# A float32 decoder layer on eight cores: the up projection computed by feature, the down projection's halves on separate columns

### What is the reference?

```python
def conv_ffn(h, w_up, conv_w, conv_b, w_down):
    S = h.shape[1]
    u = h @ w_up
    up = jnp.pad(u, ((0, 0), (CONV_WIDTH - 1, 0), (0, 0)))
    c = conv_b
    for j in range(CONV_WIDTH):
        c = c + conv_w[j] * up[:, j:j + S]
    gate, val = jnp.split(c, 2, axis=-1)
    return (jax.nn.gelu(gate, approximate=False) * val) @ w_down
...
    x = x + rms_norm(merged @ w_out[l], post_mix_norm[l])
    h = rms_norm(x, pre_ffn_norm[l])
    x = x + rms_norm(conv_ffn(h, w_up[l], conv_w[l], conv_b[l], w_down[l]), post_ffn_norm[l])
```

### What was edited?

Up: neither of its units is split any more. The weights become the stationary operand, in 128x128 tiles of plain float32, and the 66 tokens move, so that the result comes out by feature and the four transposes of a pair go. The norm of a token, until now a scale per partition in ACT's copy, is broadcast by a small matmul (`rs2_b`) and multiplied in by DVE. Both halves of `h2T` are copied by ACT, and nothing is split into `act_hi` and `act_lo`. Down: weights and activation are plain float32 too; the two feature tiles of a unit write to two halves of the partitions (`OWN * f`), which the same `fold` adds at the end. The ACT and DVE steps that split the activation go.

```diff
-FILLS = [(n, i) for n, (name, u) in enumerate(UNITS) if name != "D" and not (name in HALVES and u % 2 == 0)
+FILLS = [(n, i) for n, (name, u) in enumerate(UNITS) if name not in ("U", "D") and not (name in HALVES and u % 2 == 0)
...
-    return UNITS[n][0] == "U" and UNITS[n][1] % 2 == 1
+    return UNITS[n][0] in ("U", "D")
...
-UP_AFTER = {(AT["U", 2 * u + 2] if u < PAIRS - 1 else AT["D", PAIRS - 1 - DOWN_LAG]): u for u in range(PAIRS)}
+UP_AFTER = {AT["U", 2 * u + 1]: u for u in range(PAIRS)}
 CLOSE = AT["BA", 0]
 GELU_AFTER = {n + 1: u for n, u in UP_AFTER.items()}
-DOWN_AFTER = {n + 2: u for n, u in UP_AFTER.items()}
...
-        h2_whole = place("h2_whole", [P, 4, QN])
+        h2T = place("h2T", [P, KC, QN])
+        diag2, rs2_b = place("diag2", [QN, QN]), place("rs2_b", [P, QN])
...
-                        dst = h2_whole[:, :, :] if half else act_hi[:, 0:4, :]
-                        tell(act.activation(dst, per_query(4 + half, 4), ACT.Copy), h2_hi)
+                        tell(act.activation(h2T[:, 4 * half:4 * half + 4, :], per_query(4 + half, 4), ACT.Copy), h2_copied)
...
-                if name == "U" and i % 2:
-                    u = i // 2
-                    act.wait_ge(unit_done, done(n))
-                    act.wait_ge(rs2_ready, 1)
-                    if u >= 2:
-                        act.wait_ge(ut_done, u - 1)
-                    tell(act.activation(u_sb[u % 2][:, :], fill, ACT.Copy, scale=rs2[:, :]), fill_read["act"])
...
-                if n in DOWN_AFTER:
-                    u = DOWN_AFTER[n]
-                    act.wait_ge(a_ready, 2 * u + 2)
-                    if u >= DOWN_LAG:
-                        act.wait_ge(unit_done, done(AT["D", u - DOWN_LAG]))
-                    tell(act.activation(a_hl[u % DOWN_LAG][:, :, 0:OWN], a_raw[u % 2][:, :, :], ACT.Copy), a_hi)
...
-                    dve.wait_ge(h2_hi, 1)
-                    tell(dve.tensor_tensor(act_lo[:, 0:4, :], per_query(4, 4), act_hi[:, 0:4, :].bitcast(F32), ALU.subtract),
-                         h2_split)
                     tell(dve.scalar_tensor_tensor(x2[:, :], m_a[:, :], rs[:, 0:1], x2[:, :], ALU.mult, ALU.add), x2_ready)
                     low_until(AT["U", 2])
                     dve.wait_ge(x2_sq, 1)
                     root(ss[:, 2:3], var[0:QN, 0:1], DM)
-                    tell(dve.tensor_tensor(rs2[:, :], rs2[:, :], c("halo")[0:QN, :], ALU.mult), rs2_ready)
+                    tell(dve.tensor_scalar(diag2[:, :], ident[0:QN, 0:QN], rs2[:, :], c("halo")[0:QN, :], ALU.mult, ALU.mult), rs2_ready)
...
+                    if u >= DOWN_LAG:
+                        dve.wait_ge(unit_done, done(AT["D", u - DOWN_LAG]))
                     for j in range(2):
                         b = 4 * u + 2 + j
-                        tell(dve.scalar_tensor_tensor(a_raw[u % 2][:, j, :], cv[u % 2][:, 2 + j, :], conv[:, 3, b:b + 1],
+                        tell(dve.scalar_tensor_tensor(a_raw[u % DOWN_LAG][:, j, :], cv[u % 2][:, 2 + j, :], conv[:, 3, b:b + 1],
                                                       ge[u % 2][:, j, :], ALU.add, ALU.mult), a_ready)
                 if n in UP_AFTER:
 
                     u = UP_AFTER[n]
-                    four, v, src = slice(4 * u, 4 * u + 4), cv[u % 2], per_query(3 + u % 2, 4)
-                    dve.wait_ge(ut_done, u + 1)
+                    four, v, src = slice(4 * u, 4 * u + 4), cv[u % 2], us[u % 2]
+                    if u == 0:
+                        dve.wait_ge(rs2_bcast, 1)
+                        run(dve.tensor_copy(rs2_b[:, :], ps[:, 0, 0:QN]))
+                    dve.wait_ge(unit_done, done(n))
+                    tell(dve.tensor_tensor(src[:, :, :], per_query(3 + u % 2, 4), bc(rs2_b[:, :], 4), ALU.mult), u_read)
...
-                if n in DOWN_AFTER:
-                    u = DOWN_AFTER[n]
-                    dve.wait_ge(a_hi, u + 1)
-                    tell(dve.tensor_tensor(a_hl[u % DOWN_LAG][:, :, OWN:], a_raw[u % 2][:, :, :], a_hl[u % DOWN_LAG][:, :, 0:OWN].bitcast(F32),
-                                           ALU.subtract), a_split)
-                if n >= AT["G", 0] and n + 1 not in UP_AFTER and n != AT["BH", 0]:
+                if n >= AT["G", 0] and n != AT["BH", 0]:
                     low_until(split_ahead(n))
...
-                elif name == "U" and half:
-
-                    pe.wait_ge(h2_hi, 2)
-                    for k in range(4):
-                        ins = pe.matmul(ps[0:QN, bank_of(*FILLS[q]), :], h2_whole[:, k, :], raw[SLOT[n]][:, 512 * k:512 * k + 512],
-                                        start=False, stop=k == 3)
-                    ins.then_inc(unit_done, 1)
-                    return
-                elif name == "U":
-                    pe.wait_ge(h2_split, 1)
...
+            def up_unit(n, i):
+
+                u, half = i // 2, i % 2
+                split_weights(n)
+                if i == 0:
+                    pe.wait_ge(h2_copied, 2)
+                if half == 0 and u >= 2:
+                    pe.wait_ge(u_read, u - 1)
+                dst = per_query(3 + u % 2, 4)
+                for k in range(4):
+                    for f in range(4):
+                        at = 512 * k + P * f
+                        ins = pe.matmul(dst[:, f, :], raw[SLOT[n]][:, at:at + P], h2T[:, 4 * half + k, :],
+                                        start=half == 0 and k == 0 and f == 0, stop=half == 1 and k == 3,
+                                        skip_group_check=True)
+                ins.then_inc(unit_done, 1)
+
             def down_unit(n, i):
 
 
                 split_weights(n)
-                pe.wait_ge(a_split, i + 1)
+                pe.wait_ge(a_ready, 2 * i + 2)
+                w = raw[SLOT[n]][:, :].rearrange("p (f c) -> p f c", f=2)
                 for half in range(2):
                     for f in range(2):
-                        a = a_hl[i % DOWN_LAG][:, f, :]
-                        opens, closes = i == 0 and f == 0, i == PAIRS - 1 and f == 1
-                        hi, lo = weights(n, 2, f, slice(512 * half, 512 * half + 512))
-                        if opens:
-                            pe.matmul(ps[:, 6 + half, :], a, hi, start=True, stop=False, skip_group_check=True)
-                        ins = pe.matmul(ps[0:OWN, 6 + half, :], a[:, 0:OWN], lo, start=False, stop=False, skip_group_check=True)
-                        if not opens:
-                            ins = pe.matmul(ps[:, 6 + half, :], a, hi, start=False, stop=closes, skip_group_check=True)
+                        ins = pe.matmul(ps[OWN * f:OWN * (f + 1), 6 + half, :], a_raw[i % DOWN_LAG][:, f, :],
+                                        w[:, f, 512 * half:512 * half + 512], start=i == 0, stop=i == PAIRS - 1)
...
-                if n in UP_AFTER:
-                    u = UP_AFTER[n]
-                    q = FILLS.index((AT["U", 2 * u + 1], 0))
-                    pe.wait_ge(fill_read["act"], read(q))
-                    if u >= 2:
-                        pe.wait_ge(conv_done, u - 1)
-                    else:
-                        pe.wait_ge(h2_split, 1)
-                    turn(per_query(3 + u % 2, 4), u_sb[u % 2], 4).then_inc(ut_done, 1)
+                if n == AT["U", 0]:
+                    pe.wait_ge(rs2_ready, 1)
+                    pe.matmul(ps[:, 0, 0:QN], ones[0:QN, :], diag2[:, :], start=True, stop=True).then_inc(rs2_bcast, 1)
```

More of the change, by code:

```diff
@@ L293, in build @@
         ge = [place(f"ge{i}", [P, 2, OWN], F32, hg_at + KB + 512 * i) for i in range(2)]
-        a_raw = [place(f"a_raw{i}", [P, 2, OWN], F32, hg_at + 2 * KB + 512 * i) for i in range(2)]
-        a_hl = [place(f"a_hl{i}", [P, 2, 2 * OWN], F32R, hg_at + 3 * KB + KB * i) for i in range(DOWN_LAG)]
+        a_raw = [place(f"a_raw{i}", [P, 2, OWN], F32, hg_at + 2 * KB + 512 * i) for i in range(DOWN_LAG)]
         both = place("both", [P, DM], F32, table_at)
         junk = place("junk", [QN, DM], F32, hg_at + 9 * KB)
-        u_sb = [place(f"u_sb{i}", [QN, 512], F32, hg_at + 9 * KB + 2 * KB * i) for i in range(2)]
+        us = [place(f"us{i}", [P, 4, QN], F32, hg_at + 9 * KB + 2 * KB * i) for i in range(2)]
         cv = [place(f"cv{i}", [P, 4, OWN], F32, hg_at + 13 * KB + KB * i) for i in range(2)]
@@ L405, in build @@
         merged_ready, mt_done, m_hi, m_split = sem("merged_ready"), sem("mt_done"), sem("m_hi"), sem("m_split")
[L406 to L409, removed]
+        wo_sq, h2_ready, x2_ready, x2_sq, h2t_done, h2_copied, rs2_ready, rs2_bcast = (
+            sem("wo_sq"), sem("h2_ready"), sem("x2_ready"), sem("x2_sq"), sem("h2t_done"), sem("h2_copied"), sem("rs2_ready"), sem("rs2_bcast"))
+        u_read, conv_done, gelu_done, a_ready = sem("u_read"), sem("conv_done"), sem("gelu_done"), sem("a_ready")
         half_done, both_ready = sem("half_done"), [sem("both_ready_act"), sem("both_ready_dve")]
@@ L1273, in _ @@
                     values_unit(n, name, i)
+                elif name == "U":
+                    up_unit(n, i)
```

### What did one profiled run look like?

How to read it: one execution, slowest core, us unless ns; L and a number is a source line. 1 busy time by engine, 2 the same in 40 slices (tenths; PEclk the granted TensorE clock), 3 DMA queues, 4 the chain that set the end, 5 groups by cost and what they waited for, 6 DMA issues and landing times.

```text
span 426.2 us, 5292 instructions; the slowest of 8 cores (414.3 to 426.2 us)
## 1 busy us (share of the span) xinstructions
PE 382.0 (90%) x2066; PEld 279.6 (66%) x2066; DVE 280.6 (66%) x347; ACT 191.4 (45%) x196; POOL 9.4 (2%) x14
## 2 busy tenths in 40 slices
PE   0879999999999599999998889999669999999973
PEld 0558899788699578699978557665334444554541
DVE  3673998462621056743576876978865799989983
ACT  3760243720410141323453876445535467775831
POOL 0030100000000000000000000000000000000000
PEclk9988899999998979999999969999898999999987
DMA  8960122932427852343376566769999999999600
GB/s 155 335 251 2 40 72 89 291 98 75 136 95 240 169 160 98 118 178 101 115 258 221 175 226 230 249 195 283 327 344 343 349 338 352 344 329 315 242 0 25
DMA packets 15692, 84.83 MB, mean 199 GB/s; under 512 B 1660, under 2 KB 4860, under 8 KB 6196
## 3 DMA queue, kind: packets, MB, share of 16 engines
q1 hardware_dynamic: 11936, 81.46, 57.6%
q10 hardware_dynamic: 3732, 3.04, 3.3%
HBM read 84.22 MB, written 0.28 MB: 198 GB/s over the span
## 4 chain that ended last, share of the span: by engine, by line
PE 73%; DVE 11%; DMA 6%; ACT 5%; ACTq 4%; issue 1%; SPq 1%; DVEq 0%
PE ps L993 18%; PE ps L994 17%; PE ps L995 17%; PE ps L1113 8%; DVE w_lo L693 4%; ACTq L573 4%; DMA x_raw<-in_xT 3%; DMA raw<-in_stream 3%; ACT w_hi L516 2%; PE ps L1264 2%; PE ps L1137 1%; PE ps L1139 1%; PE ps L1188 1%; PE ps L1147 1%; DVE x_sum L714 1%
## 5 line engine op out<-in xcount | busy, mean ns | idle before, releaser
L693 DVE TENSOR_TENSOR w_lo<-raw,w_hi 128x2048 fp32r<-128x2048 f32 (+1 forms) x64 | 145.6, 2276 | 45.5 <-ACT w_hi L516 43.6
L516 ACT ACTIVATE w_hi<-raw 128x2048 fp32r<-128x2048 f32 x63 | 120.7, 1916 | 79.5 <-PE ps L995 40.3
L993 PE MATMUL ps<-xw_hi,w_hi 128*128 128x512 f32 (+1 forms) x128 | 51.0, 398 | 19.5 <-DVE w_lo L705 11.9
L993 PE MATMUL ps<-w_hi,act_hi 128*66 128x512 f32 x132 | 56.7, 429 | 1.7 <-DVE act_lo L910 1.7
L993 PE MATMUL ps<-w_hi,xw_hi 128*128 128x256 f32 (+2 forms) x160 | 53.7, 336 | 0.9 <-ACT sl L609 0.9
L995 PE MATMUL ps<-w_hi,act_lo 128*66 128x512 f32 x132 | 54.0, 409 | 0.0
L994 PE MATMUL ps<-w_lo,act_hi 128*66 128x512 f32 x132 | 53.9, 409 | 0.0
L995 PE MATMUL ps<-w_hi,xw_lo 128*128 128x256 f32 (+2 forms) x160 | 53.2, 332 | 0.0
L994 PE MATMUL ps<-w_lo,xw_hi 128*128 128x256 f32 (+2 forms) x160 | 53.1, 332 | 0.0
L994 PE MATMUL ps<-xw_lo,w_hi 128*128 128x512 f32 (+1 forms) x128 | 49.6, 387 | 0.0
L995 PE MATMUL ps<-xw_hi,w_lo 128*128 128x512 f32 (+1 forms) x128 | 49.2, 384 | 0.0
(11 more groups left out here) (187 smaller groups left out, 394.7 us busy)
## 6 DMA issues: line engine op xcount, KB each, us to landing
raw<-in_stream SPq DMA_DIRECT2D x74, 1024.0 KB, 12.2
x_raw<-in_xT SPq DMA_DIRECT2D x4, 512.0 KB, 11.1
raw<-in_stream SPq DMA_DIRECT2D x2, 512.0 KB, 9.7
table<-lines_scratch ACTq DMA_DIRECT2D x8, 128.0 KB, 12.1
table<-lines_scratch ACTq DMA_DIRECT2D x4, 194.0 KB, 12.2
con<-in_consts SPq DMA_DIRECT2D x1, 338.5 KB, 15.0
w_post<-in_post ACTq DMA_DIRECT2D x1, 264.0 KB
w_pre<-in_pre ACTq DMA_DIRECT2D x1, 264.0 KB
```

The source lines that it names most:

```text
L516: tell(act.activation(w_hi[HI[n]][:, :], raw[SLOT[n]][:, :], ACT.Copy), hi_done)
L693: tell(dve.tensor_tensor(w_lo[SLOT[n]][:, cols], raw[SLOT[n]][:, cols], w_hi[HI[n]][:, cols].bitcast(F32), ALU.subtract), lo_done)
L993: pe.matmul(dst, w[0], m[0], start=first and i == 0, stop=False)
```

### What were the times without the change?

| | |
|---|---|
| median of 3 runs | 428.56 us |
| the profiled execution: span of the slowest core | 426.2 us |
| cores of that execution | 414.3 to 426.2 us, granted clock 0.950 to 0.969 |
| PE busy | 382.0 us, 90% of the span |
| DVE busy | 280.6 us, 66% |
| ACT busy | 191.4 us, 45% |
| DMA | 84.83 MB, mean 199 GB/s |

### Did it help?

New time over old: 1.083, so slower.

The changed kernel takes 467.33 us (median of 4 runs, 463.88 to 475.74), the kernel before 429.50 us beside it: a ratio of 1.083, 95% interval 1.077 to 1.089. That is 38 us slower, on the side that was forecast but outside the range. Some executions of these kernels show a lower granted clock on one die and take longer, and the ratios leave them out. The profiled execution spans 465.8 us on its slowest core; the eight cores span 453.9 to 465.8 us, each at a mean granted clock of 0.886 to 0.896 (0.950 to 0.969 before).

A forecast was written before the change was run, and what follows sets the result against it. PE was taken as the limit after 320 us: 8.0 us of up plus 1.72 us of down make 9.72 us a pair, eleven pairs 107 us, 11 us more than before, giving 439 us, range 427 to 452.

The forecast's parts named there:

- the side that was forecast: Whole kernel: slower by over 1%, given a chance of 0.73.
- PE is the limit of the stage, and relieving DVE and ACT pays only at the end: Up and down stage after 320 us: PE busy 10.00 of every 10 us; DVE and ACT relief counts only in last 15 us.
- The granted clock is at full speed, and stays out of the sum: Up and down stage, 320 to 400 us: PE runs at full granted clock, so no time was added for it.
- a clock below full speed adds more: Slower direction: a reduced clock would add time beyond the up to 19 us for halves in series; no size or chance given.
- 64 records of full weights and 66 columns take 0.125 us each, 8.0 us a pair: Up's matmuls on PE: the weight load bounds each record, making a pair's up part 8.0 us against 6.5 before.
- Down's two halves run together, 1.72 us a unit: Down projection on PE: four plain matmuls on separate column strips overlap, 1.72 us against 1.85 before and 3.44 in series.
- A pair costs 9.72 us and the stage 11 us more: Eleven up and down pairs: 107 us from 320.5 us, ending at 427.4 against about 416.5 before.
- DMA keeps up: Weight loading in the stage: a pair's 3.1 MB takes about 9.2 us at 340 GB/s, within the 9.72 us pair.
- the forecast's other side: Up's records at 0.107 us: pair 8.57 us, down ends near 415, time 427 us, no slower; within 1% given 0.19.
- its likeliest case: Whole kernel: 439 us, with pairs of 9.72 us at full clock and the tail after the down projection unchanged.

### Why was the prediction wrong?

The change made the kernel slower, as forecast, but by 38 us where 11 were forecast (467.33 us against 439 and a range up to 452). The main cause of the measured outcome is TensorE's clock. The new up projection enters its stage at the 1.2 GHz level, to which the clock drops while PE waits for the residual's norm, and its matmuls do not bring it back to 2.4 GHz. The first 320 records of up took 68.5 us at a granted clock of 0.50, where cores at 1.00 took 35.9 us: 33 us, and 1 us more on the first down unit. The rest, some 4 us, is what the change costs at full clock.

Point by point:

- *PE is the limit of the stage, and relieving DVE and ACT pays only at the end.* Right. With down's part alone put into the old kernel, DVE's splits before the last units gone, the time was 425.4 us, 1.0% less.
- *The granted clock is at full speed, and stays out of the sum.* This is the step that failed. The prediction took the clock from the stretches of the kernel before and priced every new record at it; "a clock below full speed adds more" was said in passing, with no time. Yet those stretches showed a clock of 0.86 in the first 10 us of the stage. Shorter ones show why: it had dropped to 0.50 in the wait, and it came back behind matmuls of 512 columns, which the change takes out of the first five pairs. That the cure would go, and nothing replace it, was to be read from the diff. Four further kernels show it, each the changed one with a single edit. With four unused 512-column matmuls put behind the first up unit, the kernel took 440.6 us and every core of the profiled execution ran at 1.00 after them. With the down units, which are 512 columns wide, moved three pairs forward, it took 450.5 us and the clock returned with the first of them, near 350 us instead of 394. With 128 columns streamed per weight load instead of 66, the loads unchanged, it took 432.2 us and the clock returned without any wide matmul within 6 us. With six unused wide matmuls in the wait ahead of the stage, all eight cores of the profiled execution entered it at 1.00, and seven kept that through five pairs of up and spanned 422 to 431 us; one lost it 3 us into the stage and spanned 456 us, and as the slowest core sets the time, this kernel took 459.9 us. Why that one core lost it is not settled. In the four executions with the wide matmuls behind the first up unit no core spanned more than 440.9 us, so none of them shows such a loss.
- *64 records of full weights and 66 columns take 0.125 us each, 8.0 us a pair.* The mechanism, bound by the weight load, was right, and the size 10% too high. At full clock they took 7.29 us a pair between down units (0.114 us each) and 0.112 us each where up ran alone (288 in 32.16 us). The interval had been read from two records that stood alone before matmuls of another kind; the six narrow ones beside them, at 0.107 us, were the better guide. That 128 columns cost no more than 66 (288 records in 32.21 and 32.16 us) shows that the streaming does not set the interval and speaks for the load as the bound. The Trainium skill, page "TensorE: Matmul & The Clock Gate", section "LDWEIGHTS (loading the stationary operand)", gives the load in nanoseconds as the columns divided by 1.2, an estimate of 107 ns for 128 columns; the trace comes close to it at full clock, with 112 ns a record.
- *Down's two halves run together, 1.72 us a unit.* Right: 1.87 us between pairs of up and 1.75 us where five units followed each other (8.73 us), against 3.44 us for four matmuls of 512 columns on one set of columns, as up had them before. The Trainium skill, page "TensorEngine Tiling (Array Packing)", section "Key Properties", says that different tiles can load and multiply in parallel, and the trace agrees.
- *A pair costs 9.72 us and the stage 11 us more.* Too high even at full clock. There a pair costs 9.16 us, against 8.29 before, and on a core that kept the clock the eleven pairs took 99.8 us from the first up record to the fold, against 97.3 us before and 107 forecast: up's part came to 79.7 us and not 88, down's to 20.0 and not 18.9. The cores that kept the clock spanned up to 431 us with the added wide matmuls in it, against 425 to 428 us for the slowest core before. So the kernel at full clock lies between the forecast's other side, 427 us, and its likeliest case, 439 us; that the measured time is far above both is the clock.
- *DMA keeps up.* Right: with pairs of 9.16 us at full clock the DMA share was 0.96 to 1.00 and PE still busy 10.00 of every 10 us; at half clock the share fell to 0.33 to 0.55 from 340 us on, because PE freed slots slowly.

The Trainium skill, page "TensorE: Matmul & The Clock Gate", section "What's actually happening", says that "the default state is throttled, and activity releases the throttle". The drop in the wait agrees with this. The changed kernel's stage does not, if a busy PE in the profile is taken for activity: PE and PEld were busy 10.00 of every 10 us from 330 to 390 us, and the clock stayed at 0.50. Here the measurement decides.

### What carries over to other kernels?

Before making the stationary operand full and the moving one narrow, look for a wait ahead of the stage and ask which matmuls bring the clock back there: if the narrow ones come first, price the stage at both levels of the clock. A row of PEclk at 5 with PE at 9 was lost time here that no list of waits showed. Four unused wide matmuls near the front of the stage were worth 27 us, and they only won back part of what the change had lost: at 440.6 us the kernel was still slower than the one before, at 429.5 us. Of the whole change only down's part, taken alone, was a gain. On several cores the slowest one decides, so a cure that worked on seven of eight hardly showed in the time.

### What did the runs show of the hardware that was not expected?

- In most cases the stream of up's matmuls (full weights, 66 columns) kept the clock that it found: it ran for over 60 us at 0.50 on all eight cores that entered it low, and for 32 us at 1.00 on seven of eight that entered it high. The eighth lost the full clock after 3 us.
- Streaming 128 columns instead of 66 behind a full plain float32 weight load cost nothing in time at full clock (288 records in 32.21 and 32.16 us), and the clock came back within 6 us on all eight cores.
- Two plain float32 matmuls of 64 stationary columns, on different halves of the array's columns, took nearly the time of one: four in 1.87 us, against 3.44 us for four on one set of columns.
